# Query columns of half the tokens first and the other half in the last pieces, with the token spill spread over the decode

## The chip, the cores and the metric

The kernel runs on one core of one Trainium2 chip. The metric is the device time in microseconds of one execution of the whole program; the lower the better. TensorE is called PE in the rows, VectorE DVE, ScalarE ACT, GpSimd POOL and SyncE SP; PEld is PE's weight load.

## The reference

One inference step of a decoder layer. The tokens of a prompt (16 meta tokens and 512 new ones) and 32 tokens of eight running sequences (four new ones each, called the samples here) go through one input projection; then come stick-breaking attention, a short convolution and mLSTM memory side by side, an output projection and an MLP. The part that matters here is the projection and the attention of the samples over their cache of 4096 past positions:

```python
def project(x, w_in, b_i, b_f):
    p = x @ w_in
    qa, ka, va, bc, cc, xc, qm, km, vm, om, im, fm = jnp.split(p, _split_points(), axis=-1)
...
k_past = cache_k[l][page_table].reshape(bs, past, H_ATT, HEAD_DIM)
v_past = cache_v[l][page_table].reshape(bs, past, H_ATT, HEAD_DIM)
...
h_att = sb_attend(qa, k_all, v_all, bias_l, q_pos_s, k_pos_s)
```

Everything is float32. `w_in` has 2048 rows and 6664 columns.

## The kernel before, in words

The function `phase_project` does two things at once: it computes `x @ w_in` for all 560 tokens, and it runs the attention of the samples over the cached pages (the decode). The rest of the kernel (`phase_mix` and the MLP) starts when it has ended.

**The projection.** The output has 53 units of 128 columns (52 whole ones and one for the gates). Two units make a pair, and a pair is computed in four chunks: a chunk is 512 rows by 256 columns of `w_in` (512 KB), all 560 tokens. The two units of the gates take two chunks. That makes `NCHUNK` = 106 chunks. A product in float32 is made of three matmuls on split operands (`xh`, `xl`, `wh`, `wl`), so a chunk is 4 x 3 matmuls for each of two units and each of two halves of the tokens: 48 matmuls. Queries have no use for the meta tokens, so a half of their tokens is 272 columns; a half of the others is 280 or 272. The samples are the last 32 tokens, in the second half. The way of a chunk: ACT issues the load into one of three `raw` buffers (`load_w`, L290), ACT rounds it into `wh` (`high`, L582), DVE subtracts for `wl` (`low`, L710), PE multiplies (L472 to L474) into four banks `G`. At the end of a pair ACT copies the banks out (`evac`, L612; for queries also the samples' columns into `qs`, L604) and issues the store to `prj_scratch` (`store`, L619). `load_w` of chunk n waits until `low` of chunk n-3 is done.

**The decode.** There are 64 steps, eight sequences times eight. A step k: POOL gathers 2 MB of keys (L418, two buffers), DVE transposes them (`k_transpose`, L727, one buffer `kT`), PE makes the scores `S` (L505). After eight steps ACT and DVE make the weights of the sequence (`probabilities`, `stick`, up to L745), PE turns them (`turn`, L533) and ACT copies them (`weights`, L651). A step's values (2 MB, two halves of 1 MB in three buffers, loaded by SP at L318) are multiplied by `weigh` (L520), `LAG` = 9 slots after the step's scores.

**The order.** It is written out by hand as slots k from -16 to 72; each engine walks the same slots. Slots -16 to -1 hold one query chunk each (the 16 query chunks, `QCHUNK`), since the scores need the samples' queries. Slots 0 to 9 hold one chunk each; `first_chunk` spreads 77 chunks evenly over slots 9 to 64 (one or two a slot) and leaves `LIGHT` = 4 for the slots from 65 (the tail), in which no scores are left. PE's order in a slot is: first half of the turn (when there is one), the chunks, second half of the turn, scores, `weigh`. The token operands `xh` and `xl` also go to memory for a later phase (`spill_x`, L350): eight transfers of 1120 KB by SP, behind chunks 7 to 14. In the tail SP also loads two heads back (`load_heads`, L339) and a chain of small DVE and ACT steps makes the gates.

## Time and profile before

| what | us |
|---|---|
| median of three runs | 2782.72 (2782.23 to 2789.82) |
| time of the profiled execution | 2774.81 |
| its span on the core | 2773.1 |
| PE busy in the span | 2686.1 (97%) |
| DVE busy | 1931.1 (70%) |
| ACT busy | 1094.9 (39%) |
| POOL busy | 339.3 (12%) |

All times in the text are from the start of the span of this one execution. The time lies 1.7 us above the span. A matmul's busy time overlaps that of the next, so PE's share says little on how full it is; the distance between starts does. `phase_project` ends near 955 us.

### The profile page before, as it was taken

What the parts mean: (1) busy time and instruction counts of PE and PEld (TensorE: products, weight loads), DVE (VectorE), ACT (ScalarE), POOL (GpSimd) and SP (SyncE); (2) the same over time, 40 slices, a digit from 0 to 9 for tenths busy, and PEclk for the clock granted to TensorE, in tenths of its full rate; (3) what the DMA queues carried; (4) which work ended last, traced back from release to release, by engine and by line L of the source; (5) the groups of instructions that cost most, each with busy time, mean ns of one, the idle gap of its engine ahead of it and who ended that gap; (6) DMA issues with size and microseconds to landing.
All of it is one profiled execution on the core that took longest, in us unless ns stands there. A gap on an engine that the chain in (4) does not pass through costs nothing.

```text
span 2773.1 us, 58914 instructions
## 1 busy us (share of the span) xinstructions
PE 2686.1 (97%) x25059; PEld 2546.8 (92%) x25059; DVE 1931.1 (70%) x2366; ACT 1094.9 (39%) x1615; POOL 339.3 (12%) x357
## 2 busy tenths in 40 slices
PE   8999999999999898899999999999998999999998
PEld 8998988888899667799989999999998999999997
DVE  3374554554554386787987787788777888888887
ACT  3221221222221375445535555555553333333331
POOL 3011101111010131111102222222220000000000
PEclk9999999999999999999999999999999999999999
DMA  7889999999999862377536666666678757565732
GB/s 241 295 315 403 413 407 412 405 409 406 411 405 373 301 201 98 104 211 203 149 118 204 189 202 180 199 192 193 188 235 278 242 180 239 161 218 173 235 98 95
DMA packets 542216, 691.84 MB, mean 249 GB/s; under 512 B 25723, under 2 KB 467164, under 8 KB 531538
## 3 DMA queue, kind: packets, MB, share of 16 engines
q1 hardware_dynamic: 465042, 477.59, 52.2%
q0 software_dynamic: 13872, 141.28, 12.5%
q10 hardware_dynamic: 63040, 69.21, 7.3%
q8 instruction: 198, 3.24, 0.5%
q14 instruction: 64, 0.52, 0.1%
HBM read 589.21 MB, written 98.79 MB: 248 GB/s over the span
## 4 chain that ended last, share of the span: by engine, by line
PE 47%; DVE 1%; DMA 1%; SPq 1%; issue 0%; ACT 0%; DVEq 0%; ACTq 0%
PE big_G L2390 15%; PE big_G L2392 15%; PE big_G L2391 15%; DMA raw<-in_w_down 1%; PE big_G L2499 1%; SPq L2245 0%; DMA raw<-in_w_up 0%; PE big_G L2495 0%; PE big_G L2497 0%; PE big_G L2496 0%; DVE raw L2679 0%; DVE wl L2667 0%; DVE base L2679 0%; SPq L2261 0%; DVE big_xl L2687 0%
## 5 line engine op out<-in xcount | busy, mean ns | idle before, releaser
L472 PE MATMUL prj_G<-prj_xh,prj_wh 128*128 128x280 f32 (+1 forms) x1696 | 500.5, 295 | 1.7 <-issue 1.7
L474 PE MATMUL prj_G<-prj_xh,prj_wl 128*128 128x280 f32 (+1 forms) x1696 | 495.2, 292 | 0.0
L473 PE MATMUL prj_G<-prj_xl,prj_wh 128*128 128x280 f32 (+1 forms) x1696 | 494.2, 291 | 0.0
L727 DVE STREAM_TRANSPOSE prj_kT<-base 128x4096 f32<-128x4096 f32 x64 | 284.4, 4444 | 259.3 <-PE prj_S L505 259.3
L2528 ACT ACTIVATE wh<-raw 128x768 fp32r<-128x768 f32 (+1 forms) x294 | 279.6, 951 | 373.0 <-PE big_G L2392 199.4
L2667 DVE TENSOR_TENSOR wl<-raw,wh 128x768 fp32r<-128x768 f32 (+1 forms) x294 | 329.6, 1124 | 119.8 <-ACT wh L2528 119.6
L472 PEld LDWEIGHTS prj_G<-prj_xh,prj_wh 128*128 128x128 f32 x1696 | 321.3, 189 | 25.9 <-issue 24.4
L2390 PE MATMUL big_G<-big_xh,wh 128*128 128x272 f32 x1168 | 338.7, 290 | 3.4 <-ACT base L2531 1.7
L2392 PE MATMUL big_G<-big_xh,wl 128*128 128x272 f32 x1168 | 338.2, 290 | 0.0
L2391 PE MATMUL big_G<-big_xl,wh 128*128 128x272 f32 x1168 | 336.5, 288 | 0.0
L2390 PE MATMUL big_G<-ff_window,wh 128*128 128x272 f32 x1116 | 322.6, 289 | 7.1 <-DVE wl L2667 7.1
L2392 PE MATMUL big_G<-ff_window,wl 128*128 128x272 f32 x1116 | 322.6, 289 | 0.0
L2391 PE MATMUL big_G<-ff_window,wh 128*128 128x272 f32 x1116 | 321.5, 288 | 0.0
L474 PEld LDWEIGHTS prj_G<-prj_xh,prj_wl 128*128 128x128 f32 x1696 | 321.4, 189 | 0.0
L473 PEld LDWEIGHTS prj_G<-prj_xl,prj_wh 128*128 128x128 f32 x1696 | 321.1, 189 | 0.0
L710 DVE TENSOR_TENSOR prj_wl<-prj_raw,prj_wh 128x1024 fp32r<-128x1024 f32 x106 | 127.1, 1209 | 179.0 <-ACT prj_wh L582 178.6
L582 ACT ACTIVATE prj_wh<-prj_raw 128x1024 fp32r<-128x1024 f32 x106 | 111.6, 1059 | 333.7 <-DMA prj_raw<-in_w_in 264.7
L2679 DVE TENSOR_TENSOR raw<-raw 128x1024 f32<-128x1024 f32 (+1 forms) x220 | 237.5, 1098 | 5.4 <-DVE big_wl L2667 0.5
L2390 PEld LDWEIGHTS big_G<-big_xh,wh 128*128 128x128 f32 x1168 | 220.0, 188 | 3.8 <-DVEq L2726 1.9
L2391 PEld LDWEIGHTS big_G<-big_xl,wh 128*128 128x128 f32 x1168 | 220.4, 189 | 0.0
L2392 PEld LDWEIGHTS big_G<-big_xh,wl 128*128 128x128 f32 x1168 | 219.8, 188 | 0.0
L2390 PEld LDWEIGHTS big_G<-ff_window,wh 128*128 128x128 f32 x1116 | 211.6, 190 | 8.1 <-DVE wl L2667 8.1
(484 smaller groups left out, 6035.2 us busy)
## 6 DMA issues: line engine op xcount, KB each, us to landing
prj_v_nat<-in_cache_v SPq DMA_DIRECT2D x242, 512.0 KB, 8.1
raw<-in_w_up SPq DMA_DIRECT2D x128, 512.0 KB, 4.4
u_scratch<-base SPq DMA_DIRECT2D x60, 952.0 KB, 6.6
ff_window<-u_scratch SPq DMA_DIRECT2D x70, 816.0 KB, 7.3
prj_raw<-in_w_in ACTq DMA_DIRECT2D x103, 512.0 KB, 17.8
raw<-in_w_down SPq DMA_DIRECT2D x120, 384.0 KB, 4.7
raw<-in_w_out SPq DMA_DIRECT2D x60, 512.0 KB, 4.9
ff_left_over<-in_w_down SPq DMA_DIRECT2D x80, 192.0 KB, 6.4
```

Source lines behind the costliest of these rows:

```text
L472: mm(out, w_hi[:, k, m], xh[:, k0 + k, cols], start=(first and k == 0), stop=False)
L473: mm(out, w_hi[:, k, m], xl[:, k0 + k, cols], start=False, stop=False)
L474: last = mm(out, w_lo[:, k, m], xh[:, k0 + k, cols], start=False, stop=(end and k == nk - 1))
L582: A(wh[n % WH][:, :, :], raw[n % RAW][:, :, :], ACT.Copy).then_inc(hi_done, 1)
L710: V.tensor_tensor(wl[n % WH][:, :, :], raw[n % RAW][:, :, :], wh[n % WH][:, :, :].bitcast(F32), ALU.subtract).then_inc(lo_done, 1)
L727: V.transpose(flat(kT[:, :, :, :, :].rearrange("p r h b i -> p r (h b i)")), flat(k_nat[k % 2][:, :, :]))\
L2390: mm(out, w_hi, x_hi, start=start, stop=False, skip_group_check=onto)
L2391: mm(out, w_hi, x_lo, start=False, stop=False, skip_group_check=onto)
L2392: return mm(out, w_lo, x_hi, start=False, stop=stop, skip_group_check=onto)
L2528: A(ring(ring_h, n, wide), src, ACT.Copy).then_inc(hi_done, 1)
L2667: V.tensor_tensor(ring(ring_l, n, wide), src, ring(ring_h, n, wide).bitcast(F32), ALU.subtract).then_inc(lo_done, 1)
L2679: V.tensor_tensor(out, in0, in1, op).then_inc(sum_done, 1)
```

## The change

`NCHUNK` becomes 122. The 16 query chunks in slots -16 to -1 multiply only the second half of the tokens (24 matmuls each instead of 48). The first half of the tokens is done by 16 new chunks at the end, which load the same columns of `w_in` again. `first_chunk` now puts 81 whole chunks and 8 half ones into slots 9 to 64, counting a half one as two thirds of a whole one, and leaves 8 half ones (`LIGHT` = 8) for the tail: one in each of slots 65 to 72. A pair of half chunks uses one bank for each unit, and two pairs in a row use different banks. Each half has an `evac` and a `store` of its own (272 columns for the second half, 288 with the meta columns for the first), so that there are 61 places instead of 53. `spill_x` goes from slots -16 to -9 to slots 9, 15, 21 up to 51. In the first turn alone (slot 9) PE does its chunk before the first half of the turn, and the scores before the second; ACT does `weights` of that sequence behind the stores.

```diff
-NCHUNK = 4 * (NUNIT // 2) + 2
-QCHUNK = 4 * (HA // 2)
+NQPAIR = HA // 2
+QCHUNK = 4 * NQPAIR
+NWHOLE = 4 * (NUNIT // 2) + 2
+NCHUNK = NWHOLE + QCHUNK
+GATE_AT = HA
+NPLACE = NUNIT + HA
...
-LIGHT = 4
+LIGHT = 8
...
-    if k <= NB * NSTEP + 1:
-        return QCHUNK + LAG + (NCHUNK - QCHUNK - LAG - LIGHT) * (k - LAG) // (NB * NSTEP + 1 - LAG)
-    return NCHUNK - LIGHT + LIGHT * (k - NB * NSTEP - 1) // (LAG - 1)
+    if k <= TAIL_SLOT + 1:
+        whole = 3 * (NWHOLE - QCHUNK - LAG)
+        work = (whole + 2 * (QCHUNK - LIGHT)) * (k - LAG) // (TAIL_SLOT + 1 - LAG)
+        return QCHUNK + LAG + work // 3 if work <= whole else NWHOLE + (work - whole) // 2
+    return NCHUNK - LIGHT + LIGHT * (k - TAIL_SLOT - 1) // (LAG - 1)
...
-SPILL_AT = 7
+SPILL_EVERY = 6
...
+def pair_halves(p):
+
+    return (1,) if p < NQPAIR else (0, 1) if p < NUNIT // 2 else (0,)
+
+
+def pair_banks(p, j):
+
+    if p < NQPAIR:
+        return (2 * j + 1 - p % 2,)
+    return (2 * j, 2 * j + 1) if p < NUNIT // 2 else (2 * j + p % 2,)
...
-                sp.wait_ge(chunk_done, SPILL_AT + n)
+                sp.wait_ge(chunk_done, first_chunk(LAG + SPILL_EVERY * n))
...
-                if 0 <= k + QCHUNK < 8:
-                    spill_x(k + QCHUNK)
+                if k >= LAG and (k - LAG) % SPILL_EVERY == 0 and (k - LAG) // SPILL_EVERY < 8:
+                    spill_x((k - LAG) // SPILL_EVERY)
...
-                for half in range(2):
+                for half, bank in zip(halves, banks):
...
-                if b >= 0 and s == 0:
+                if b > 0 and s == 0:
                     turn(b, 0)
                 for n in chunks_of(k):
                     chunk(n)
-                if b >= 0 and s == 0:
+                if b == 0 and s == 0:
+                    turn(b, 0)
+                if b > 0 and s == 0:
                     turn(b, 1)
...
                     scores(k)
+                if b == 0 and s == 0:
+                    turn(b, 1)
...
-                ac.dma_start(dram["prj_scratch"][u], stage[n % STAGE][:, :]).then_inc(stored[n % STAGE], 16)
+                ac.dma_start(dram["prj_scratch"][u][:, cols], stage[n % STAGE][:, cols]).then_inc(stored[n % STAGE], 16)
```

ACT at the end of the first pair of queries, in the order before (the copies to `base` are the samples' columns, `prj_stage` is what is stored, `prj_raw` are loads of `w_in`):

```order
L582 ACTIVATE prj_wh<-prj_raw 128x1024
L604 ACTIVATE base<-prj_G 128x32
L612 ACTIVATE prj_stage<-prj_G 128x544
L604 ACTIVATE base<-prj_G 128x32
L612 ACTIVATE prj_stage<-prj_G 128x544
L619 DMA prj_scratch<-prj_stage 128x560 x2
L290 DMA prj_raw<-in_w_in 128x4x256
L582 ACTIVATE prj_wh<-prj_raw 128x1024
```

and in the order of the change, at the same place:

```order
L637 ACTIVATE prj_wh<-prj_raw 128x1024
L669 ACTIVATE base<-prj_G 128x32
L673 ACTIVATE prj_stage<-prj_G 128x272
L669 ACTIVATE base<-prj_G 128x32
L673 ACTIVATE prj_stage<-prj_G 128x272
L683 DMA prj_scratch<-prj_stage 128x272 x2
L329 DMA prj_raw<-in_w_in 128x4x256
L637 ACTIVATE prj_wh<-prj_raw 128x1024
```

The sequence is the same; only the copied and stored columns are fewer, while the chunk that PE does beside it is half as long.

PE in slots 8 and 9, before (`prj_S` are scores, `prj_X` turns, `prj_O` is `weigh`; the chunk's 48 matmuls stand between the two turns):

```order
1217 L474 MATMUL prj_G<-prj_xh,prj_wl 128x280
1218 L505 MATMUL prj_S<-prj_kT,prj_qd 32x128 x32
1219 L533 MATMUL prj_X<-ident,prj_prob 128x128 x4
1220 L472 MATMUL prj_G<-prj_xh,prj_wh 128x280
...
1267 L474 MATMUL prj_G<-prj_xh,prj_wl 128x280
1268 L533 MATMUL prj_X<-ident,prj_prob 128x128 x4
1269 L505 MATMUL prj_S<-prj_kT,prj_qd 32x128 x32
1270 L520 MATMUL prj_O<-prj_v_nat,base 8x256 x16
```

and with the change:

```order
833 L513 MATMUL prj_G<-prj_xh,prj_wl 128x280
834 L556 MATMUL prj_S<-prj_kT,prj_qd 32x128 x32
835 L511 MATMUL prj_G<-prj_xh,prj_wh 128x280
...
882 L513 MATMUL prj_G<-prj_xh,prj_wl 128x280
883 L584 MATMUL prj_X<-ident,prj_prob 128x128 x4
884 L556 MATMUL prj_S<-prj_kT,prj_qd 32x128 x32
885 L584 MATMUL prj_X<-ident,prj_prob 128x128 x4
886 L571 MATMUL prj_O<-prj_v_nat,base 8x256 x16
```

The chunk has moved ahead of the first half of the turn, and the scores ahead of the second.

SP's queue before, from the last value load ahead of the decode (`prj_v_nat`) to the next one:

```order
L318 DMA prj_v_nat<-in_cache_v 128x1024
L350 DMA x_scratch<-prj_xh 128x2240 x4
L350 DMA x_scratch<-prj_xl 128x2240 x4
L85 TENSOR_LOAD prj_pages
L85 ISA x2
L318 ISA
L318 DMA prj_v_nat<-in_cache_v 128x1024
```

and with the change, at the second of the eight places of the spill, inside the decode:

```order
L85 TENSOR_LOAD prj_pages
L85 ISA x2
L357 ISA
L357 DMA prj_v_nat<-in_cache_v 128x1024
L389 DMA x_scratch<-prj_xh 128x2240
L85 TENSOR_LOAD prj_pages
L85 ISA x2
```

One transfer of the spill now stands between the value loads of two slots, instead of all eight ahead of them.

## Rows read from the trace of the kernel before

**Rows 1.** Windows by stage: bounds, length, busy (count) by engine, clock, DMA share, GB/s.
```profile
core 0: us, PE busy (x) PEld busy (x) DVE busy (x) ACT busy (x) POOL busy (x), PEclk, DMA share, GB/s
23.40:127.80 104.40, 104.35 (x816) 104.28 (x816) 24.34 (x18) 25.72 (x48) 8.52 (x15) 0.98 0.79 279
127.80:199.80 72.00, 68.04 (x962) 64.89 (x961) 50.99 (x27) 17.86 (x31) 11.78 (x8) 1.00 0.86 315
199.80:208.00 8.20, 8.20 (x52) 8.20 (x53) 5.40 (x2) 1.54 (x2) 1.65 (x1) 0.79 0.40 124
208.00:902.30 694.30, 686.38 (x9027) 614.94 (x9025) 362.49 (x204) 148.83 (x244) 76.94 (x60) 1.00 1.02 404
300.00:800.00 500.00, 492.26 (x6447) 441.44 (x6436) 266.75 (x150) 110.76 (x188) 54.95 (x40) 1.00 1.03 408
902.30:954.70 52.40, 44.61 (x474) 34.33 (x471) 14.19 (x35) 14.37 (x19) 0.00 (x0) 0.90 0.85 320
```

**Rows 2.** Timeline of PE, two slots of the decode: start, length, engine, line.
```profile
419.22 1.95 PE L505 MATMUL prj_S<-prj_kT,prj_qd 128*32 128x128 f32 x64
...
435.22 1.96 PE L505 MATMUL prj_S<-prj_kT,prj_qd 128*32 128x128 f32 x64
437.00 1.91 PE L520 MATMUL prj_O<-prj_v_nat,base 128*8 128x256 f32 x32
...
445.07 1.95 PE L505 MATMUL prj_S<-prj_kT,prj_qd 128*32 128x128 f32 x64
```

**Rows 3.** Waits of PE from 208 to 902.3: in total, times, longest.
```profile
PE prj_O L520 <- DMA prj_v_nat<-in_cache_v: 7.7, 8, 1.8
```

**Rows 4.** DMA issues from 300 to 800: count, size, median us to landing.
```profile
prj_v_nat<-in_cache_v SPq DMA_DIRECT2D x160, 512.0 KB, 9.4
prj_raw<-in_w_in ACTq DMA_DIRECT2D x55, 512.0 KB, 21.2
prj_scratch<-prj_stage ACTq DMA_DIRECT2D x28, 280.0 KB, 11.3
base<-in_cache_k,prj_key_rows POOLq DMA_INDIRECT x40, 12.7
```

**Rows 5.** Timeline of ACT at the end of the third query pair.
```profile
97.73 0.62 ACT L612 ACTIVATE prj_stage<-prj_G 128x544 f32<-128x544 f32 x1
98.38 0.34 ACTq L619 DMA_DIRECT2D prj_scratch<-prj_stage  x1
98.77 1.22 ACTq L290 DMA_DIRECT2D prj_raw<-in_w_in  x1
100.42 1.06 ACT L582 ACTIVATE prj_wh<-prj_raw 128x1024 fp32r<-128x1024 f32 x1 [2.07 <-DMA prj_raw<-in_w_in]
```

**Rows 6.** Timeline of DVE at the same place.
```profile
101.51 1.23 DVE L710 TENSOR_TENSOR prj_wl<-prj_raw,prj_wh 128x1024 fp32r<-128x1024 f32 x1 [10.43 <-ACT prj_wh L582]
```

**Rows 7.** DMA issues from 48 to 66, around the first gather of keys.
```profile
prj_raw<-in_w_in ACTq DMA_DIRECT2D x4, 512.0 KB, 9.6
...
base<-in_cache_k,prj_key_rows POOLq DMA_INDIRECT x1, 11.6
```

**Rows 8.** DMA issues up to 24: a load of weights with little beside it.
```profile
prj_raw<-in_w_in ACTq DMA_DIRECT2D x1, 512.0 KB, 3.9
```

**Rows 9.** Timeline of PE around the first turn.
```profile
193.88 1.95 PE L505 MATMUL prj_S<-prj_kT,prj_qd 128*32 128x128 f32 x64
199.79 0.66 PE L533 MATMUL prj_X<-ident,prj_prob 128*128 128x128 f32 x4 [3.96 <-DVE prj_prob L745]
...
208.54 1.95 PE L505 MATMUL prj_S<-prj_kT,prj_qd 128*32 128x128 f32 x64
```

**Rows 10.** Timeline of DVE around the first turn.
```profile
198.45 1.28 DVE L745 SCALAR_TENSOR_TENSOR prj_prob<-prj_prob,prj_factor,prj_left 128x1024 f32<-128x1024 f32 x1
199.65 4.44 DVE L727 STREAM_TRANSPOSE prj_kT<-base 128x4096 f32<-128x4096 f32 x1
```

**Rows 11.** DMA issues from 40 to 140: the spill of the tokens.
```profile
x_scratch<-prj_xh SPq DMA_DIRECT2D x4, 1120.0 KB, 7.9
```

**Rows 12.** Waits of PE in the tail, from 902.3 to 954.7.
```profile
PE prj_O L520 <- DMA prj_v_nat<-in_cache_v: 6.2, 1, 6.2
```

**Rows 13.** Timeline of SP's queue in the tail.
```profile
919.08 4.33 SPq L339 DMA_DIRECT2D base<-prj_scratch  x6
924.18 1.44 SPq L318 DMA_DIRECT2D prj_v_nat<-in_cache_v  x2
```

More of the change, by code:

```diff
@@ L461, in _, with product_of @@
             pe.wait_ge(xl_done, XT)
-            def product_of(n, u, j, nk, width, k0, first, end):
+            def product_of(n, u, j, halves, banks, nk, width, k0, first, end):
                 w_hi = flat(wh[n % WH][:, :, :]).rearrange("p (k n) -> p k n", k=nk)
@@ L467, in product_of @@
                 m = slice(j * P, (j + 1) * P) if width == 2 * P else slice(0, P)
-                for half in range(2):
+                for half, bank in zip(halves, banks):
                     cols = half_columns(u, half)
-                    out = G[:, 2 * j + half, 0:cols.stop - cols.start]
+                    out = G[:, bank, 0:cols.stop - cols.start]
                     for k in range(nk):
@@ L487, in chunk @@
                     for j in range(2):
[L488 to L490 removed]
+                        if part == 0:
+                            bank_free(p, j)
+                        last = product_of(n, pair_units(p) + j, j, pair_halves(p), pair_banks(p, j), CK, 2 * P, CK * part,
+                                          part == 0, part == 3)
                         if part == 3 and j == 0:
@@ L593, in _, with evac @@
                   ACT.Copy).then_inc(xh_done, 1)
-            def evac(u):
-                if u % 2 == 0 and u != U_GATE:
-                    ac.wait_ge(unit0_done, u // 2 + 1)
-                else:
-                    ac.wait_ge(chunk_done, unit_chunks(u))
-                at = half_columns(u, 0).start
-                banks = G[:, 2 * (u % 2):2 * (u % 2) + 2, 0:(T - at) // 2]
-                if u < HA:
-                    A(qs[:, u, :], G[:, 2 * (u % 2) + 1, HALF_M - NS:HALF_M], ACT.Copy)
-                n = place(u)
+            def evac(n):
+                p, j = pair_of_place(n)
+                if n == GATE_AT or j == 1:
+                    ac.wait_ge(chunk_done, chunks_until(n))
+                else:
+                    ac.wait_ge(unit0_done, p + 1)
                 if n >= STAGE:
                     ac.wait_ge(stored[n % STAGE], 16 * (n // STAGE))
-                out = two(stage[n % STAGE][:, at:T])
+                row = stage[n % STAGE]
+                u = U_GATE if n == GATE_AT else pair_units(p) + j
+                if u >= HA:
+                    at = half_columns(u, 0).start
+                    first = 0 if n == GATE_AT else 2 * j
+                    out, banks = two(row[:, at:T]), G[:, first:first + 2, 0:(T - at) // 2]
+                else:
+                    half, bank = pair_halves(p)[0], pair_banks(p, j)[0]
+                    out, banks = row[:, half_columns(u, half)], G[:, bank, 0:HALF_M]
+                    if half == 1:
+                        A(qs[:, u, :], G[:, bank, HALF_M - NS:HALF_M], ACT.Copy)
                 if U_MO <= u < U_GATE:
@@ L666, in _ @@
                     queries(b)
-                if late >= 0 and turning == 0:
-                    if late > 0:
-                        output(late - 1)
+                if late > 0 and turning == 0:
+                    output(late - 1)
                     weights(late, 0)
@@ L675, in _ @@
                     high(n)
-                if late >= 0 and turning == 0:
+                for n in ending(k):
+                    evac(n)
+                if late > 0 and turning == 0:
                     weights(late, 1)
-                for u in ending(k):
-                    evac(u)
                 for n in ahead[1:]:
                     high(n)
-                for u in ending(k):
-                    store(u)
+                for n in ending(k):
+                    store(n)
+                if late == 0 and turning == 0:
+                    for half in range(2):
+                        weights(0, half)
                 while loaded < min(NCHUNK, first_chunk(k + 2) + RAW):
```

51 lines of the change are left out of this document (36 added, 15 removed).

## The prediction

> **What bounds the kernel now.** I read the windows by stage first, then PE's timeline and its waits, then the DMA issues. In the query stage, 23.4 to 127.8 us, 816 matmuls (17 chunks, the 16 of the queries and the one of slot 0) follow each other without a gap: 104.4/17 = 6.14 us a chunk [rows 1]. PE alone bounds it; DMA moves 279 GB/s there, against 408 in the decode. In the decode the distance between scores is 16.0 us in a slot of two chunks and 9.85 us in a slot of one [rows 2]. Scores take 1.78 (437.00 - 435.22); `weigh` is modelled at 1.91 and hands over after some 1.84, so a slot costs 3.6 us and 6.2 us for each chunk. PE waits only 7.7 us for values between 208 and 902.3 [rows 3], so PE bounds the decode too, but barely: DMA is at 408 GB/s and a share of 1.03 [rows 1]. In the tail PE waits once for 6.2 us [rows 12]. The reader is to see two bounds almost level, PE the later one nearly everywhere, and PE's work in this phase is the same after the change.
>
> **The stage of the queries.** Sixteen chunks lose half of their matmuls: 8 x 6.14 = 49.1 us of PE less ahead of the first scores. Not all of it is gained, because what stood behind 6.14 us must now stand behind 3.07. Three things come late.
>
> (a) The end of a pair. PE ended chunk 12 of the queries at about 97.6; ACT then copies (0.62), stores, issues a load that holds it until 100.0, and rounds the next chunk from 100.42 for 1.06 us [rows 5]; DVE subtracts from 101.51 for 1.23 [rows 6]. The chunk after next is ready at 102.74, 5.1 us behind the end, and PE has 3.07 us of work for that time. That is 2.1 us of waiting, at three pairs (behind the fourth stands the gate chunk, a whole one): 6.3 us. The shorter copy saves some 0.3 us of each, which I leave out.
>
> (b) The gathers of keys. Two of them are issued in this stage, behind chunks 4 and 9. The first takes 11.6 us, and loads of weights issued beside it take 9.6 [rows 7] instead of 3.9 [rows 8]. From issue to ready this is 9.6 to 11.6 plus 1.06 + 1.23 and small gaps, 12 to 14 us; with three buffers PE has 3 x 3.07 = 9.2 us of work in that time. So it waits 3 to 5 us at each gather; I take 7 for both, since the second partly coincides with an end of a pair.
>
> (c) The value loads at 24 to 31 us delay the first weights in the same manner; low bound 0, high bound 4, I take 1.7.
>
> Together 15 us are lost again, between 6 (the pairs' ends alone) and 22 (gathers at their high end, and waits long enough for the clock to fall). So the first scores come 49 - 15 = 34 us earlier: at about 94 instead of 127.8. That the spill leaves this stage (eight times 1120 KB [rows 11]) is what keeps DMA from being a bound of its own here.
>
> On the clock: after the 3.96 us wait in slot 9 [rows 9] the granted clock of the next 8.2 us was 0.79 [rows 1], so part of it stood at 1.2 GHz; from the turn to the next scores it is 8.75 us [rows 9], for two half turns of 0.9 and a chunk of 6.2, so 1.6 us went there. The Trainium skill ("TensorE: Matmul & The Clock Gate", section "What's actually happening") says that the throttled state is the default and activity releases it. By that rule each of the longer waits of (b) would be followed by such a stretch, by the rows 1.5 us each, which is in my high bound and not in the 15.
>
> **The first turn.** PE waits 3.96 us for the weights [rows 9]. With the chunk ahead of the turn that wait is filled. What is late next is `kT` for the scores of slot 9: DVE transposes it behind the weights, 199.65 to 204.09 [rows 10]. Before, these scores start at 208.54 [rows 9]; now at 204.1, when the transpose ends. Gain 4.4 us; the second half of the turn waits for ACT's copy of the first, which the scores' 1.8 us hide.
>
> **The decode.** Slots 9 to 64 hold 81 whole and 8 half chunks instead of 77 whole ones: 85 whole ones' worth, so 8 x 6.2 = 49.5 us more for PE. This is the work that left the queries, and it lies on the path at full price. Is DMA able to follow? From the 500 us of rows 1 and 4: 40 steps, 204 MB, 12.5 us and 5.1 MB a slot, 408 GB/s. The change adds 0.167 chunk a slot until slot 61 (0.17 x 6.2 = 1.0 us), with its load and its share of the stores 0.11 MB, and one spill in six slots, 1.15/6 = 0.19 MB. That is 5.4 MB in 13.5 us: 401 GB/s. The demand falls slightly, and two slots of one chunk no longer follow each other, after which most of the waits for values come. Against that, the slot with a spill has 6.4 MB. SP issues the spill behind the value loads of the slot before, and nothing is queued behind it that could have started, since the next value loads wait for `weigh`; so it costs bandwidth alone, 2.8 us of it at 408 GB/s in a slot that has some slack. I take 7.7 us of waits down to 3.7 (bounds 0 and 7.7 + 8 x 1.5 = 20): -4. In slots 61 to 64 two or three half chunks stand in a slot, 9.8 us for two, with 1 MB of weights; three buffers turn around in 14.6 us there, while a load took 21.2 us in the saturated decode [rows 4] and 9.6 beside one gather [rows 7]. The keys are fetched by then, and some slack is left from before: +1.5 (0 to 6).
>
> The Trainium skill ("DMA: Bandwidth & Descriptors", section "Specifications") puts the fabric's ceiling at 435 GB/s. By it DMA would have room at 401 and all of the value waits could go, and the sum would be 4 us lower. The rows show 408 at a share of 1.03, so I don't count on it.
>
> **The tail.** PE's work is equal (8 half for 4 whole). The wait of 6.2 us comes because SP issues six loads of heads for 4.33 us and then the values [rows 13]; that stays. With a half chunk in each slot, five of the eight stand ahead of that wait and three behind, instead of two whole ones on each side. I count -2 (bounds -4 and +4, the latter if the 8 loads of weights, four more than before, or DVE's gate chain hold up a chunk).
>
> **The sum.** -49.1 + 15 - 4.4 + 49.5 - 4 + 1.5 - 2 = +6.5 us, less some 0.5 for the clock of slot 9 that doesn't fall: +6. Against the profiled execution 2774.8 + 6 = 2780.8. The median of the runs is 7.9 us above that execution, so the forecast for a median is 2782.7 + 6 = 2789. A change counts as one from 0.3%, 8.3 us, about what a measurement of this kernel can tell.
>
> **The rivals.**
>
> 1. *The query stage gives back nearly all.* If gathers and pair ends cost only 6 us instead of 15, value waits vanish (-7.7) and the tail gives 4: -49.1 + 6 - 4.9 + 49.5 - 7.7 + 0 - 4 = -10, 2773. For it: DMA is far from full in that stage. Against: rows 7, a load beside a gather is three times as long as one alone. Chance 0.10.
>
> 2. *The query stage stays bound by loads of weights.* If loads beside the gathers take 15 us or more and the clock falls behind each wait, 22 us are lost instead of 15, and the value waits stay as they were: +6 + 7 + 4 = +17, 2800. It decides from about 12 us of landing time in this stage; rows 7 show 9.6 to 11.6. Chance 0.25.
>
> 3. *Weights become the bound of the decode.* Mechanism: three `raw` buffers; each turns around in landing + 2.4 us. At 1.54 chunks in 13.5 us PE takes three chunks in 26.3 us; a landing above 23.9 us makes PE wait in every slot, at the rows' 21.2 [rows 4] it doesn't. At 25 us it would be 1.1/3 us for each of 81 chunks, 30 us. For it: the weights get the longest landing of all queues. Against: part of the 21.2 is queueing that eases when PE slows. Chance 0.08, with about half of that price: 2805.
>
> 4. *The change does nothing*: PE's work is conserved, all lost time is found again, and the gains of turn and values pay for the lost 15. This is the near side of my forecast.
>
> **How the numbers follow.** Forecast (within -4 and +12 of before) 0.57, rival 1 0.10, rival 2 0.25, rival 3 0.08. The forecast's own range is 2779 to 2795. Of its 0.57 some 0.12 lies above +8.3, and of rival 2 (its price being +9 to +20) some 0.20. So slower 0.12 + 0.20 + 0.06 = 0.38, faster 0.09, same 0.53. The range of 8 in 10 goes from -6 to +18: 2777 to 2801; rival 1 at its full price and rival 3 are left out.
>
> **What would show it.** The first scores near 94 us, with PE waits in the query stage that sum to about 15 (above 20: rival 2; below 9: rival 1), a pair's end showing PE waiting for L710. Scores of slot 9 starting right at the end of a transpose. From the first turn to the last slot with scores some 45 us longer than before, with value waits below 7.7 and next to no PE wait on `wl` (many: rival 3). The tail within 4 us of its 52.4 us. Everything behind it unchanged. I would be wrong at the root if chunks in the decode cost less than 6.2 us or PE's matmul count in the phase weren't the same.

## The result, and the profile after

The changed kernel takes **2808.07 us** in the median of six runs (2798.86 to 2813.06). The kernel before, in six runs beside it on the same chip, takes 2786.27 (2782.18 to 2793.0). The ratio is 1.0071, with a 95% interval of 1.0051 to 1.0091: 21.8 us slower, where +6 was forecast. It also lies above the range that was given.

The profiled execution of the changed kernel took 2805.78 us, 2.3 below its median. That of before took 2774.81, 11.5 below its median in this comparison. So the two traces differ by 31.0 us and the medians by 21.8, and 9 us of the traces' difference belong to a lucky execution of before. In the later comparisons, on three chips, before has medians of 2787.3 to 2787.8; on one chip its single runs went from 2770.05 to 2795.23, on another from 2778.23 to 2801.13. Such a scatter of 0.8 to 0.9% will matter for several verdicts.

The first view is the windows by stage, changed kernel: up to the scores of slot 0, up to those of slot 9, up to those of slot 63, and up to the end of the last turned output. The columns are those of [rows 1].

```profile
23.60:91.90 68.30, 60.33 (x432) 59.30 (x433) 24.37 (x19) 23.54 (x48) 8.82 (x14) 0.93 0.80 264
91.90:168.50 76.60, 74.86 (x1012) 71.51 (x1012) 55.19 (x28) 21.78 (x36) 11.79 (x8) 1.00 0.88 323
168.50:911.30 742.80, 723.98 (x9208) 655.14 (x9208) 372.27 (x209) 159.10 (x256) 76.01 (x60) 0.99 1.00 391
911.30:984.00 72.70, 60.61 (x672) 47.66 (x670) 24.96 (x48) 20.25 (x28) 0.67 (x2) 0.93 0.93 353
```

[Rows 1] cut the decode at other places, so here is the third of these windows, from scores to scores, in the kernel before:

```profile
208.50:884.50 676.00, 668.08 (x8798) 599.08 (x8796) 357.65 (x196) 146.34 (x241) 76.52 (x59) 1.00 1.02 406
```

From these windows, and the starts of the same instructions in the two traces, the 31.0 us are:

| stretch | before | after | difference | forecast |
|---|---|---|---|---|
| start of the scores of slot 0 | 127.8 | 91.9 | -35.9 | -34 |
| from there to the scores of slot 9 | 80.7 | 76.6 | -4.1 | -4.4 |
| scores of slot 9 to those of slot 63 | 676.0 | 742.8 | +66.8 | about +46 |
| from there to the last turned output | 70.1 | 72.7 | +2.6 | -2 |
| behind it | 1818.5 | 1820.1 | +1.6 | 0 |

The first two lines came as forecast. The loss stands in the third. There the windows show 410 more matmuls (8 whole chunks are 384) and DMA that moved 290.1 MB instead of 274.2 MB at a lower rate, 391 instead of 406 GB/s. Next come PE's waits in the three stretches from 23.6, 168.5 and 911.3 (total, times, longest), which answer to [rows 3] and [rows 12]:

```profile
PE prj_G L511 <- DVE prj_wl L776: 7.7, 4, 3.9
...
PE prj_O L571 <- DMA prj_v_nat<-in_cache_v: 7.6, 7, 3.3
PE prj_X L584 <- DVE prj_prob L811: 6.6, 3, 4.3
PE prj_G L511 <- ACT prj_stage L673: 3.1, 1, 3.1
PE prj_G L511 <- DVE prj_wl L776: 1.5, 1, 1.5
PE prj_S L556 <- DVE prj_kT L793: 1.5, 1, 1.5
...
PE prj_X L584 <- DVE prj_prob L811: 6.5, 1, 6.5
PE prj_G L511 <- DVE prj_wl L776: 4.3, 1, 4.3
PE prj_O L571 <- DMA prj_v_nat<-in_cache_v: 0.7, 1, 0.7
```

Two things are to be seen. The waits for values did not fall: 7.6 us, against 7.7 in [rows 3]. And a wait is there that [rows 3] and [rows 12] do not have: PE waits at the turn (L584) for the weights of the sequence, which DVE ends at L811. It costs 6.6 us in the decode and 6.5 in the tail.

The longest of them in the decode is in slot 49. PE's timeline there (start, length, engine, line, wait in brackets):

```profile
701.67 1.95 PE L556 MATMUL prj_S<-prj_kT,prj_qd 128*32 128x128 f32 x64
703.44 1.91 PE L571 MATMUL prj_O<-prj_v_nat,base 128*8 128x256 f32 x32
...
709.62 0.66 PE L584 MATMUL prj_X<-ident,prj_prob 128*128 128x128 f32 x4 [4.27 <-DVE prj_prob L811]
```

ACT ahead of it:

```profile
693.71 1.25 ACT L707 ACTIVATE prj_prob<-prj_S,prj_brow 128x512 f32<-128x512 f32 x1 [3.26 <-PE prj_S L556]
694.73 3.83 ACT L697 ACTIVATE prj_qd<-base 32x32 f32<-32x32 f32 x16
698.58 1.06 ACT L637 ACTIVATE prj_wh<-prj_raw 128x1024 fp32r<-128x1024 f32 x1
699.55 0.62 ACT L673 ACTIVATE prj_stage<-prj_G 128x560 f32<-128x560 f32 x1
701.77 0.64 ACT L673 ACTIVATE prj_stage<-prj_G 128x560 f32<-128x560 f32 x1 [1.61 <-PE prj_G L513]
702.31 1.05 ACT L637 ACTIVATE prj_wh<-prj_raw 128x1024 fp32r<-128x1024 f32 x1
```

And DVE:

```profile
699.68 1.23 DVE L776 TENSOR_TENSOR prj_wl<-prj_raw,prj_wh 128x1024 fp32r<-128x1024 f32 x1 [1.45 <-ACT prj_wh L637]
703.39 1.23 DVE L776 TENSOR_TENSOR prj_wl<-prj_raw,prj_wh 128x1024 fp32r<-128x1024 f32 x1 [2.49 <-ACT prj_wh L637]
704.53 0.42 DVE L800 TENSOR_SCALAR prj_left<-prj_prob 128x512 f32<-128x512 f32 x1
...
708.28 1.28 DVE L811 SCALAR_TENSOR_TENSOR prj_prob<-prj_prob,prj_factor,prj_left 128x1024 f32<-128x1024 f32 x1
```

The probabilities are on ACT at 693.7. But DVE's queue holds `low` for **both** chunks of slot 49 ahead of `stick`. The second `low` needs the second `high`, and ACT comes to that only behind 16 copies of queries (3.83 us) and an `evac` whose second half waits 1.61 us for PE. DVE stands idle for 1.45 + 2.49 us with the weights of the sequence in its own queue, starts on them at 704.5 and ends at 709.6, when PE has been without work for 4.3 us. The table of before has exactly 11 chunks in every 8 slots, and gives one chunk to each slot with a turn and none to slot 65. The table of the change has 12 or 13 in 8 (15 in the last eight, with the half ones); it gives two to slots 25 and 49, where the waits are 1.7 and 4.3 us, and one to slot 65, where the wait is 6.5 us. The third wait in the decode, 0.6 us, is in slot 33, which has one chunk.

### The profile page after: what moved, and what is told of

Read it like the earlier page. It is cut to its first block and busy times, and to the rows that moved or that the text cites. A ratio compares the mean times of both kernels' runs of the same rounds, so it can differ in the third digit from the quotient of the medians.

```text
span 2804.1 us, 59012 instructions
## 1 busy us (share of the span) xinstructions
PE 2694.2 (96%) x25059; PEld 2553.2 (91%) x25059; DVE 1949.7 (70%) x2382; ACT 1113.1 (40%) x1639; POOL 337.2 (12%) x357
## 5 line engine op out<-in xcount | busy, mean ns | idle before, releaser
L511 PE MATMUL prj_G<-prj_xh,prj_wh 128*128 128x280 f32 (+1 forms) x1696 | 504.5, 297 | 18.8 <-DVE prj_wl L776 13.8
L776 DVE TENSOR_TENSOR prj_wl<-prj_raw,prj_wh 128x1024 fp32r<-128x1024 f32 x122 | 147.2, 1213 | 235.0 <-ACT prj_wh L637 234.5
L637 ACT ACTIVATE prj_wh<-prj_raw 128x1024 fp32r<-128x1024 f32 x122 | 128.8, 1059 | 390.4 <-DMA prj_raw<-in_w_in 311.7
```

Of the source, the lines that this page charges most:

```text
L511: mm(out, w_hi[:, k, m], xh[:, k0 + k, cols], start=(first and k == 0), stop=False)
L637: A(wh[n % WH][:, :, :], raw[n % RAW][:, :, :], ACT.Copy).then_inc(hi_done, 1)
L776: V.tensor_tensor(wl[n % WH][:, :, :], raw[n % RAW][:, :, :], wh[n % WH][:, :, :].bitcast(F32), ALU.subtract).then_inc(lo_done, 1)
```

## The experiments

Two causes were in question: the order on ACT and DVE where sequences end (theory A in the expectations), and DMA, which must move 16 MB more in the decode than before (theory B, above all by the spill). Theory C came after the first four runs: DMA and PE bound the decode about equally. A further rival was that the first turn gives something back later. All ratios are to the kernel before on the same chip, with a 95% interval. The runs were made on several chips, so a difference between two changed kernels is given by their ratios too where it matters.

**The first turn alone, in the kernel before.** PE does the chunk of slot 9 ahead of the first half of the turn, and the scores ahead of the second. ACT's part of the change goes with it (not shown): it copies the weights of this sequence behind the stores, and at the later turns it does `evac` ahead of the second half of the weights.

```diff
-                if b >= 0 and s == 0:
+                if b > 0 and s == 0:
                     turn(b, 0)
                 for n in chunks_of(k):
                     chunk(n)
+                if b == 0 and s == 0:
+                    turn(b, 0)
...
                     scores(k)
+                if b == 0 and s == 0:
+                    turn(b, 1)
```

> The kernel before with another part alone: in slot 9 the chunk stands ahead of the first half of the turn and the scores ahead of the second. All theories: the scores of slot 9 start 4 to 5.5 us earlier (203 to 204.5 instead of 208.5 us), since the 3.96 us wait and the slow clock behind it go, and the end of the decode comes as much earlier; the whole is 4 to 6 us faster, if no later wait takes it back.

Measured: 2789.33 us (2781.67 to 2796.67, twelve runs), ratio 1.0009 (0.9992 to 1.0025). The timeline of PE in this kernel shows what becomes of the 4.4 us:

```profile
204.12 1.96 PE L505 MATMUL prj_S<-prj_kT,prj_qd 128*32 128x128 f32 x64 [1.51 <-DVE prj_kT L733]
...
222.64 1.89 PE L520 MATMUL prj_O<-prj_v_nat,base 128*8 128x256 f32 x16 [5.01 <-DMA prj_v_nat<-in_cache_v]
```

The scores of slot 9 start at 204.1, 4.4 us ahead of [rows 9], after a short wait for the transpose, as forecast. One slot later PE waits 5.0 us for values. The expected 4 to 6 us don't come: a gain ahead of a transfer that is late anyway is only a longer wait for it. The changed order on ACT costs nothing that this run can tell either. The last scores of this trace are later than before (901.3 against 884.5), and its value waits are 18.8 us in the decode; since the median is level, that is the scatter of executions again.

**The spill alone, in the kernel before.**

```diff
-SPILL_AT = 7
+SPILL_EVERY = 6
...
-                sp.wait_ge(chunk_done, SPILL_AT + n)
+                sp.wait_ge(chunk_done, first_chunk(LAG + SPILL_EVERY * n))
...
-                if 0 <= k + QCHUNK < 8:
-                    spill_x(k + QCHUNK)
+                if k >= LAG and (k - LAG) % SPILL_EVERY == 0 and (k - LAG) // SPILL_EVERY < 8:
+                    spill_x((k - LAG) // SPILL_EVERY)
```

> The kernel before with one part of the change alone: the eight transfers of the token spill leave slots -16 to -9 and go to slots 9, 15, 21 up to 51. Theory A (the 20 us come from ScalarE's and VectorE's order around the ends of sequences, the spill costs little): within 3 us of the kernel before, first scores still at 128 us, waits of TensorE for values at most 10 us in the decode (7.7 before). Theory B (the spill takes the decode's last DMA room, which is at 408 GB/s): value waits of 20 us or more, time +10 us or more.

Measured: 2815.59 us (2808.03 to 2821.09, five runs), ratio 1.0110 (1.0092 to 1.0129): 28 us slower. The window from scores to scores and the value waits in it:

```profile
208.30:920.70 712.40, 677.57 (x8798) 603.53 (x8796) 357.98 (x196) 146.30 (x241) 73.91 (x59) 0.98 1.01 396
...
PE prj_O L520 <- DMA prj_v_nat<-in_cache_v: 31.4, 10, 6.7
```

The eight spills are 9 MB, and at 396 GB/s that is 23 us; value waits went from 7.7 to 31.4. The slower matmuls behind the longer waits come on top (a clock of 0.98 instead of 1.00). In the decode of before, bytes are paid at full price. My step "it costs bandwidth alone, in a slot that has some slack" was wrong for that kernel: there was no slack.

**The changed kernel with the spill in its old place.** The same edit the other way round:

```diff
-SPILL_EVERY = 6
+SPILL_AT = 7
```

> The changed kernel with the spill back in its old place (slots -16 to -9, behind chunks 7 to 14). Theory C: the decode is relieved of 9.2 MB, 22 us of DMA, and the query stage, which moves 264 GB/s, takes part of them: first scores 8 to 20 us later than 92 us, decode 15 to 25 us shorter; in all 0 to 10 us faster than the changed kernel. Theory A: the decode gains at most 5 us and the start loses more, so that it is 5 us or more slower than the changed kernel.

Measured: 2808.75 us (2807.0 to 2812.78, six runs), ratio 1.0079 (1.0063 to 1.0096), the same as the changed kernel. Its first two stages of interest:

```profile
23.00:107.20 84.20, 63.64 (x432) 62.48 (x432) 25.03 (x21) 24.18 (x49) 9.08 (x16) 0.84 0.92 322
...
183.50:914.50 731.00, 720.78 (x9208) 653.77 (x9208) 370.94 (x208) 158.55 (x256) 81.53 (x60) 1.00 1.00 385
```

The first scores come at 107.2 instead of 91.9, and the decode is 11.8 us shorter, less than theory C expected and more than A. So in the changed kernel the spill is worth some 12 to 15 us in either place. In before it was hidden behind the longer query stage, of which DMA left a fifth unused (share 0.79 in [rows 1]). So the spill's place does not explain the loss in the changed kernel. What halving the queries does is to take away the cover that the early spill had.

**Which bound holds the decode of before?** Two kernels take load from one side each. The first leaves out every second matmul of `w_lo` in the decode's chunks:

```diff
-                        mm(out, w_hi[:, k, m], xl[:, k0 + k, cols], start=False, stop=False)
-                        last = mm(out, w_lo[:, k, m], xh[:, k0 + k, cols], start=False, stop=(end and k == nk - 1))
+                        last = mm(out, w_hi[:, k, m], xl[:, k0 + k, cols], start=False, stop=False)
+                        if n < QCHUNK + 2 or k % 2 == 0 or (end and k == nk - 1):
+                            last = mm(out, w_lo[:, k, m], xh[:, k0 + k, cols], start=False, stop=(end and k == nk - 1))
```

> The kernel before, but in the chunks of the decode every second matmul with the low part of the weights is left out (8 of 48 in three chunks of four, 4 of 48 in the fourth; the projection is less exact), some 70 us less of TensorE's work between slots 9 and 64; DMA's work is unchanged. Theory C: the stretch from the scores of slot 9 to those of slot 63 (676 us in the trace before) can't shrink by 70 us, since its 280 MB need 670 to 685 us at 408 to 415 GB/s: less than 15 us faster, value waits of 50 us or more. Theory A: 50 us or more faster.

Measured: 2794.44 us (2783.92 to 2802.26, ten runs), ratio 1.0025 (1.0006 to 1.0043): no gain, rather a small loss.

```profile
206.90:903.80 696.90, 627.51 (x8277) 547.51 (x8276) 358.26 (x196) 146.36 (x241) 70.30 (x56) 0.95 1.00 393
...
PE prj_O L521 <- DMA prj_v_nat<-in_cache_v: 58.0, 22, 7.0
```

PE has 521 fewer matmuls, and waits 58.0 us for values instead (and 8.0 for `evac`). At 0.128 us each they were 67 us of work, but busy time fell by 41 only: 26 us went to matmuls at the lower clock (0.95). DMA moved 274.1 MB in 696.9 us, the same bytes at no higher a rate. The second kernel loads fewer columns of a part of the values:

```diff
-                    sp.dma_start(value(m, q), src).then_inc(v_in[value_slot(m)], 16)
+                    if q == 1 and m >= 16 and m < LAST:
+                        sp.dma_start(value(m, q)[:, 0:ROW // 4], src[:, 0:ROW // 4]).then_inc(v_in[value_slot(m)], 16)
+                    else:
+                        sp.dma_start(value(m, q), src).then_inc(v_in[value_slot(m)], 16)
```

> The kernel before, but of the second page quarter of each value half only the first 256 of 1024 columns are loaded (from the third sequence's values on, except the last sequence), so the decode moves 0.79 MB less a slot (15%) and the samples' attention is computed on old values. TensorE's work is unchanged. Theory C (since the run with the late spill cost 28 us: DMA is a bound of the decode level with TensorE, and every byte added is paid in value waits): value waits in the decode fall below 2 us, the kernel is 5 to 12 us faster than before. Theory A (TensorE bounds it, waits come from the order): value waits of several us stay, less than 4 us faster.

Measured: 2767.44 us (2764.8 to 2773.09, four runs), ratio 0.9927 (0.9906 to 0.9948), 20 us faster, where theory C expected 5 to 12.

```profile
210.30:879.60 669.30, 666.48 (x8797) 599.86 (x8796) 356.94 (x196) 145.73 (x241) 80.40 (x59) 1.00 0.96 355
...
PE prj_O L523 <- DMA prj_v_nat<-in_cache_v: 2.8, 1, 2.8
```

37 MB less in the decode would be 91 us at 406 GB/s; it gave 20, because then PE is the bound (666.5 busy of 669.3). So before stands close to both of its bounds: PE's floor is about 669 us in this window, and DMA's is 676 in a good execution; the traces of the two kernels with medians level with it (first turn alone, and `stick` first, below) have 697.2 and 686.6. The Trainium skill ("DMA: Bandwidth & Descriptors", section "Specifications") puts the fabric's ceiling at 435 GB/s. The traces here don't sustain it: DMA held PE up for 58 us at 393 GB/s and a share of 1.00, and the highest long stretch was 408 over 500 us [rows 1], though single slices of 17 us in the same decode reach 426.

**The same lighter loads in the changed kernel**, to see what is left of the loss when DMA is no bound:

> The changed kernel with the same part of the value loads left out as in the run of the kernel before with lighter DMA (0.79 MB a slot between the third and the last sequence; the samples' attention is computed on old values). TensorE's work is unchanged. If the turn waits and the wait of slot 56 come from weights that land late because DMA is full, they go too, and value waits with them: 15 to 25 us faster than the changed kernel, and what is left over the lighter run of the kernel before (2767) is the query stage's loss and the tail, 13 to 20 us. If they come from the order on VectorE and ScalarE alone, whatever the loads do, turn waits of 8 us or more stay and it is at most 10 us faster.

Measured: 2792.34 us (2785.6 to 2801.48, ten runs), ratio to before 1.0013 (0.9995 to 1.0030). It is 15.7 us faster than the changed kernel with all its bytes, as before gained 20 by the same edit: DMA holds up both. Against the 2767.44 of before with the same edit it is 24.9 us slower, about as much as the change costs with all the bytes (21.8). The waits in its decode and in its tail:

```profile
PE prj_X L587 <- DVE prj_prob L814: 6.0, 2, 4.3
PE prj_S L559 <- DVE prj_kT L796: 1.5, 1, 1.5
PE prj_O L574 <- DMA prj_v_nat<-in_cache_v: 0.8, 1, 0.8
...
PE prj_X L587 <- DVE prj_prob L814: 4.6, 1, 4.6
```

The value waits are gone, and of 13.1 us of turn waits 10.6 stay. So the gain in time came out as expected of waits that DMA causes, but the turn waits behaved as those of the order: they are not in the main a late transfer in disguise. And a loss of about the same size is there when DMA is no bound, so full queues alone can't be its cause.

**`stick` ahead of `low`, in the changed kernel.** The work is the same, in another order on DVE in the slots with a turn ahead:

```diff
-                for n in chunks_of(k + 1):
-                    low(n)
                 if s == 0 and 1 <= b <= NB:
                     stick(b - 1)
+                for n in chunks_of(k + 1):
+                    low(n)
```

> The changed kernel with one edit: in the slots in which a sequence's scores have ended (0 mod 8) VectorE makes the weights of that sequence ahead of the subtractions for the next slot's chunks, not behind them. Theory A (VectorE's weights wait in line behind subtractions whose weights have not landed, and TensorE's turns wait for them): the waits of the turns for L811, 13 us in the trace after (6.5 of them in slot 65), fall below 2 us, the span is 12 to 17 us shorter with the slow clock that follows them. Theory B (these waits only show that DMA is behind, and another wait takes their place): at most 5 us shorter, with more waits of TensorE for L776 or for values.

Measured: 2795.67 us (2792.04 to 2806.36, nine runs), ratio 1.0037 (1.0022 to 1.0053): 12.4 us less than the median of the change, or 9.5 by the two ratios, so 10 to 12 of the 21.8 us come back. PE's waits in the decode and the tail:

```profile
PE prj_O L571 <- DMA prj_v_nat<-in_cache_v: 10.3, 7, 2.7
PE prj_G L511 <- ACT prj_stage L673: 3.4, 1, 3.4
...
PE prj_G L511 <- DVE prj_wl L776: 6.8, 2, 4.3
```

No wait at a turn is left, and 2.7 us of what it gave appear as value waits. **The same in before:**

> The kernel before with the weights of a sequence ahead of the subtractions on VectorE. Its trace shows no wait of a turn for L811's counterpart but in slot 9, since its table gives every slot of a turn one chunk and slot 65 none. Theory A: within 3 us of the kernel before. If it is 8 us or more faster, the edit helps in another way than by those waits.

Measured: 2786.68 us (2778.22 to 2791.82, twelve runs), ratio 1.0004 (0.9987 to 1.0021). Before has one chunk in each of these slots and next to nothing to win: only its wait at the first turn becomes shorter, 1.3 instead of 4.0 us, which leaves no trace in the median, as in the first experiment. The cost belongs to the new table.

**A table that keeps the turn slots light.** Exactly 12 chunks in 8 slots, and 13 half ones left for the tail:

```diff
-LIGHT = 8
+LIGHT = 13
...
-        whole = 3 * (NWHOLE - QCHUNK - LAG)
-        work = (whole + 2 * (QCHUNK - LIGHT)) * (k - LAG) // (TAIL_SLOT + 1 - LAG)
-        return QCHUNK + LAG + work // 3 if work <= whole else NWHOLE + (work - whole) // 2
+        return QCHUNK + LAG + 12 * (k - LAG) // NSTEP
```

> The changed kernel with another table of chunks: exactly 12 chunks in every eight slots, one and two in turn, so that each sequence has the same pattern and the slot of a turn always has one chunk, and 13 half chunks instead of 8 in the tail. TensorE's work is the same. Theory A (the table before had 11 chunks in eight slots, the changed one 12.7, so that the ends of sequences meet two chunks or the end of a pair in the wrong slot): the turn waits before slot 65 (1.8, 0.7, 1.5, 4.3 us) and the wait of 5.7 us in slot 56 go, some 12 us; the wait in slot 65 stays; the tail is 57 us of work instead of 42, and its value waits of 5 us are filled: in all 12 to 18 us faster than the changed kernel. Theory B (DMA is behind): the waits come back elsewhere, within 5 us of the changed kernel.

Measured: 2798.64 us (2792.15 to 2813.34, nine runs), ratio 1.0053 (1.0031 to 1.0075): 9.4 us better than the change by the medians, but only 5 by the ratios, and their intervals overlap, so alone it is not told apart from the change. PE's waits at the turns and for values, in the decode and in the tail:

```profile
PE prj_O L569 <- DMA prj_v_nat<-in_cache_v: 10.9, 6, 2.4
PE prj_X L582 <- DVE prj_prob L809: 3.8, 2, 2.3
...
PE prj_O L569 <- DMA prj_v_nat<-in_cache_v: 6.6, 1, 6.6
```

The turn waits fall from 6.6 to 3.8 us in the decode with one chunk in every slot with a turn, so two chunks there are not needed for such a wait. The wait of slot 65, which I had expected to stay, is gone; a value wait of 6.6 us stands just ahead of that turn instead. With `stick` first as well:

> The changed kernel with both edits that were run singly: weights of a sequence ahead of the subtractions on VectorE, and exactly 12 chunks in eight slots with 13 half chunks in the tail. If the two remove different waits (turn waits in both, the wait of slot 56 and its slow clock only with the table), the gains of 12 and 9.5 us add up in part: 14 to 20 us faster than the changed kernel, 2788 to 2794. If DMA takes back what one of them frees, as it did with the first-turn edit, it is no faster than the better one (2795).

Measured: 2797.51 us (2793.72 to 2805.06, nine runs), ratio 1.0048 (1.0027 to 1.0068). The two are not additive. In the decode they take away the same waits (none at a turn is left in this trace), and the value wait in the tail is there with the table of 12 (6.8 us) and not without it (0.5).

**Where to put the spill, then.** In slots -8 to 6, behind the hurried query stage and ahead of the full decode (`stick` first; then the table of 12 as well):

```diff
-SPILL_EVERY = 6
+SPILL_EVERY = 2
+SPILL_FROM = -8
```

> The changed kernel with two edits: the weights of a sequence ahead of the subtractions on VectorE, and the spill in slots -8, -6 up to 6, where DMA moves 264 to 323 GB/s and not 400. Theory C: as the run with the first edit, with 9.2 MB less in the saturated stretch and 10 us or less lost at the start: 8 to 18 us faster than that run, so at or up to 10 us below the kernel before. Theory A: no faster than the run with the first edit alone.

> The same with the spill in slots -8 to 6. Theory C (DMA bytes between slots 9 and 63 set how long value waits last): 9 MB less there; against the run without it the decode is 5 to 12 us shorter and the start 6 us longer (as between the two runs with the first edit): 0 to 6 us faster than that run, 2784 to 2792. Theory A: equal or slower.

Measured: 2798.52 us (2795.93 to 2802.52, six runs), ratio 1.0043 (1.0026 to 1.0060); and 2796.55 us (2789.64 to 2801.86, twelve runs), ratio 1.0039 (1.0024 to 1.0054). Neither is told apart from `stick` first alone. PE has no wait left from 179.8 to 885.9 in the second one; but the scores of slot 0 are at 99.8 instead of 91.9. The spill costs in whatever stage it stands, once the queries are halved.

**Gathers and first value loads moved.** The second kernel above, with the two early gathers behind chunks 1 and 6 instead of 4 and 9, and the first values loaded in slot 0:

```diff
-                    po.wait_ge(chunk_done, 4 + 5 * n)
+                    po.wait_ge(chunk_done, 1 + 5 * n)
```

> The same again with less beside the loads of weights in the query stage: the first gathers of keys are issued behind chunks 1 and 6 instead of 4 and 9, and the first three value loads at slot 0 instead of the start. If the waits of TensorE for L776 in the query stage (7.7 us in the trace after) come from gathers and value loads that share the DMA engines with weights: first scores 2 to 6 us earlier than in the run before it. If they come from the order on ScalarE at a pair's end: no change.

Measured: 2790.21 us (2786.36 to 2796.62, twelve runs), ratio 1.0013 (0.9995 to 1.0030), 6.3 us better than without on the same chip. PE's waits for weights up to the first scores, 14.5 us without and 7.9 with it:

```profile
PE prj_G L510 <- DVE prj_wl L775: 14.5, 4, 8.4
```

```profile
PE prj_G L511 <- DVE prj_wl L776: 7.9, 4, 3.5
```

Most of that does not last in these traces: the scores of slot 0 start at 91.2 instead of 99.8, but with the first values loaded in slot 0 PE waits 9.1 us for weights in the next stage (2.7 without), and the scores of slot 9 start at 178.1 instead of 179.8. Where the rest of the 6.3 us comes from is not shown. This is the best form of the change that I found, and it isn't told apart from the kernel before.

**The loads of heads three slots later.** SP issues them in slot 69 instead of 66:

```diff
-                if k == TAIL_SLOT + 2:
+                if k == TAIL_SLOT + 5:
                     load_heads()
```

> The fastest version of the changed kernel so far (weights first on VectorE, 12 chunks in eight slots, spill in slots -8 to 6, early gathers; 2790) with one more edit: SyncE loads the two heads back in slot 69 instead of 66, so that 4.3 us of their issues no longer stand ahead of the values of the last sequence. If these issues cause the wait of the tail: value waits there (4.5 and 7.5 us) lose 3 to 5 us, and the version comes to 2785 to 2787, level with the kernel before or just below.

> The kernel before with the weights first on VectorE and the heads loaded in slot 69. The wait of the tail (6.2 us in the trace before) shrinks to 3 us or less if the heads' issues cause it: 2 to 5 us faster than the kernel before. Otherwise no change.

Measured on top of the kernel just shown: 2792.25 us (2790.47 to 2798.47, twelve runs), ratio 1.0020 (1.0006 to 1.0033), nothing won, where 3 to 5 us were expected. On the kernel before, with `stick` first: **2779.46 us** (2766.97 to 2800.28, twelve runs), ratio 0.9971 (0.9951 to 0.9992), 0.3% better than the kernel before. SP's queue in the tail of that one, to be held against [rows 13]:

```profile
942.18 5.79 SPq L318 DMA_DIRECT2D prj_v_nat<-in_cache_v  x6
948.02 0.44 SPq L335 DMA_DIRECT2D base<-in_sb_bias  x1
948.51 2.93 SPq L339 DMA_DIRECT2D base<-prj_scratch  x6
952.19 1.44 SPq L318 DMA_DIRECT2D base<-in_cache_v  x2
```

The heads now stand behind all loads of values but the last two. The longest value wait in the tail is 2.8 us in that trace, for the two loads behind the heads, where [rows 12] have 6.2; in total (4.8, 2 times) it is 1.4 us less, which is less than the 7 to 8 us by which the medians differ. The gain in time is measured; that all of it comes from this wait is not shown.

## Why the prediction was wrong

**Query stage: right in sum, not in its parts.** Forecast: 49.1 us of PE gone, 15 lost again, scores at 94. Measured 91.9, so 13.2 are lost again. The parts differ. 8.0 us are idle time, nearly all of it the four waits for `wl` (7.7), and 5.1 us are slower matmuls: 432 of them would take 55.2 us at the rate of [rows 1] and took 60.3, at a granted clock of 0.93. I had the waits at 15 and left the clock to the high bound. By my own test (waits below 9) rival 1 would have been the reading, and it would have been a false one. The Trainium skill ("TensorE: Matmul & The Clock Gate", "What's actually happening") has the throttled state as the default that activity releases; the trace agrees in the clock of 0.93 with four waits in the stretch.

**The first turn: right in place and size, wrong as a gain.** The scores of slot 9 come 4.1 us sooner relative to those of slot 0, behind a wait of 1.51 us for the transpose. Alone in the kernel before it is worth nothing that can be told (ratio 1.0009): one slot later a value load is late by as much.

**49.5 us more for PE in the decode: right.** 8 whole chunks' worth at 6.2 us, on the path at full price. The count of matmuls and the busy time bear it out.

**"Is DMA able to follow? ... -4": failed.** I compared 408 with 401 GB/s, took the small fall in demand as slack, and read 7.7 us of value waits as PE being the later bound "nearly everywhere"; the 408 was a rate of one good execution, and the changed kernel had 391 in its decode, with stretches in which DMA stood. The runs show both bounds level: 28 us for nine megabytes of spill in before, no gain from lighter matmuls, 20 us from lighter loads. In the trace the value waits stayed at 7.6. Part of this is a fault of reading one execution: that of before lay 11.5 us below its median, and the kernels with only the first turn or only `stick` changed, whose medians are level with it, show 18.8 and 11.9 us in their traces. Whether the medians hide a fall of the value waits by some of that I can't say from one trace each.

**What was not in the sum at all: the order on DVE at the turns.** This is the step that failed most. I costed the new table by its average, 1.54 chunks in a slot, and did not look at what stands in slots 17, 25 and so on. `low` for the next slot's chunks ahead of `stick` is a wait for ACT that holds up PE, the longest in the decode where there are two of them: 6.6 + 1.3 (slower clock behind it) in the decode, 6.5 in slot 65. Undoing the order alone brings back 12.4 us of the median (9.5 by the ratios), and the forecast missed the measured difference by 15.8. What is left is 1.0037, 10 us over before, not far from the forecast of 6. My paragraph on value loads and weights in the decode named DMA only, though the table moves instructions on four engines.

**Half chunks in slots 61 to 64: +1.5 forecast, nothing measured.** No wait of the list falls into them. The 3.1 us for `evac` at 817 belong to a whole chunk in slot 56, the slot in which ACT makes the queries of the next sequence. ACT's timeline there:

```profile
811.86 3.80 ACT L697 ACTIVATE prj_qd<-base 32x32 f32<-32x32 f32 x16
815.69 1.06 ACT L637 ACTIVATE prj_wh<-prj_raw 128x1024 fp32r<-128x1024 f32 x1
816.65 1.15 ACT L673 ACTIVATE prj_stage<-prj_G 128x560 f32<-128x560 f32 x2
```

The copies of queries stand ahead of `high` and `evac`, and the chunk that needs the banks waits; 2.6 us more go to the clock behind it. It is the same kind of cost as the waits of L811, on ACT. The kernel before with `stick` first has one such wait too (3.4 us), so the change doesn't own it alone.

**The tail: -2 forecast, +2.6 measured.** The value wait of 6.2 us did fall, to 0.7, which I had said would stay. In its place stand 6.5 us at the turn of slot 65 and 4.3 for `wl` in slot 69, the second being what my high bound of +4 named.

**The rivals.** Rival 3 (weights bound in the decode) did not come: 1.5 us of waits for `wl`, landing 19.9 us in the median. Rival 2 has the sign and nearly the size (+17), but its mechanism was the query stage, and that held. The time came out on its side for another reason.

In the changed kernel's traces the sum is then, in us: -35.9 (queries), -4.1 (turn), +49.5 (chunks moved, by the forecast's price), +14.4 (turn waits with their clock), +5.7 (`evac` in slot 56 and its clock), +5.8 (`wl`), -5.6 (value waits, tail and decode): +29.8 of the 31.0.

## What to carry to other kernels

Work that is moved into a stage comes in a table of whole pieces, so look at the slots with something special in them (a turn, a phase's end) and write out, for each in-order engine, what now stands ahead of the step that another engine waits for. An average per slot can't show it. Where two bounds lie within one or two per cent of each other, a small wait for one of them is not slack: take away load from each side in a kernel of its own, and take the waits of more than one execution before costing what is added. And a stage that is made shorter takes away the cover of everything that was hidden behind it.

## What the runs showed of the hardware

Over the whole decode DMA moved 391 to 396 GB/s in the slower kernels at a share of about 1.00, below the 404 to 408 of [rows 1]. Such a mean hides stretches in which DMA has almost nothing to move. One is in the kernel before with only the first turn changed (the same transfers as before, a mean of 394 instead of 406), some 16 us behind the 5.0 us wait shown above; one is in the changed kernel behind the `evac` wait of slot 56:

```profile
238.90:243.30 4.40, 4.40 (x100) 3.33 (x90) 2.71 (x1) 2.11 (x2) 0.00 (x0) 1.00 0.06 15
...
825.90:830.90 5.00, 5.00 (x108) 3.79 (x107) 2.52 (x1) 0.69 (x2) 0.00 (x0) 1.00 0.15 54
```

PE is busy in both. Cut into slices of 17 us, the decode of before has none below 381 GB/s but the last, and that of the first-turn kernel has two near 264. Since loads wait for buffers that PE sets free, it is likely, though not shown, that a wait of PE comes back as such a hole, and the hole as a later wait for values. From 170 to 700 us of the changed kernel, loads of weights, issued by ACT in pieces of 512 KB, still land as the last of all:

```profile
prj_raw<-in_w_in ACTq DMA_DIRECT2D x60, 512.0 KB, 19.9
x_scratch<-prj_xh SPq DMA_DIRECT2D x3, 1120.0 KB, 14.6
```

The spill took 7.9 us from issue to landing in the query stage of before [rows 11] and takes 14.6 here; bytes that are free in one stage are not in another. And executions of one program on one chip differed by up to 33 us (2766.97 to 2800.28 in twelve runs of before with `stick` first and late heads). That the two level bounds are the reason is not shown: with the lighter loads before scattered by 8 us in four runs, but the changed kernel by 16 us in ten.
